# Three-piece parts of the second norm for two token tiles, and an earlier split of the second gate block

### What does this kernel compute?

```python
x = x + gate1 * rmsnorm(merged @ P['w_out'][l], P['g_post_mix'][l])

h2 = rmsnorm(x, P['g_pre_ffn'][l]) * (1 + scale2) + shift2
ff = (jax.nn.silu(h2 @ P['w_ffn_gate'][l]) * (h2 @ P['w_ffn_up'][l])) @ P['w_ffn_down'][l]
x = x + gate2 * rmsnorm(ff, P['g_post_ffn'][l])
```

### What was edited?

The high and low parts of the third and the fifth tile are made in three pieces, chunks 0 to 1, 2 to 3 and 4 to 7, and not in two of four chunks; the first piece's high part is made by ScalarE between its reads of chunks 5 and 6. TensorE's gate and up groups wait for each piece where they reach it. In the plan, the split of the second gate block comes ahead of the fourth tile's `resid`, and not behind the last output group.

```diff
+def turn_pieces(t):
+    return ((0, 2), (2, 4), (4, KD)) if t in (TT // 2, TT - 1) else ((0, 4), (4, KD))
+
+def turn_count(t):
+    return sum(len(turn_pieces(u)) for u in range(t))
+
+def turn_ready(t, k):
+    return turn_count(t) + 1 + [lo <= k < hi for lo, hi in turn_pieces(t)].index(True)
...
             if j == 3:
                 if t == TT - 1:
+                    split_to(ff0 + 2)
                     plan.append(("resid", 3))
                 group("out", m, 1, t, bank=(5, 6, 7, 4, 6)[t])
...
-    split_to(ff0 + 2)
     plan += [("square2", 3), ("resid", 4)]
     split_to(ff0 + 3)
...
+            def turned_hi(t, i):
+                lo, hi = turn_pieces(t)[i]
+                if hi == KD:
+                    act.wait_ge(n2_ea, t + 1)
+                else:
+                    act.wait_ge(n2_ev, turn_count(t) - t + i + 1)
+                nc.scalar.activation(h_hi[:, lo:hi, tok(t)], h32[:, lo:hi, tok(t)], ACT.Copy).then_inc(n2_hid, 1)
...
+                    early = len(turn_pieces(t)) == 3
                     for k in range(4, KD):
                         ins = nc.scalar.activation(h32[:, k, tok(t)], ps[:, 3, (k - 4) * P:(k - 3) * P], ACT.Identity,
                                                    bias=mod[:, 3, k, cnd:cnd + 1], scale=mod[:, 2, k, cnd:cnd + 1])
+                        if early and k == 5:
+                            turned_hi(t, 0)
                     ins.then_inc(n2_ea, 1)
                 elif step[0] == "split2":
                     t = step[1]
-                    for hh in range(2):
-                        act.wait_ge((n2_ev, n2_ea)[hh], t + 1)
-                        nc.scalar.activation(h_hi[:, 4 * hh:4 * hh + 4, tok(t)], h32[:, 4 * hh:4 * hh + 4, tok(t)],
-                                             ACT.Copy).then_inc(n2_hid, 1)
+                    for i in range(len(turn_pieces(t))):
+                        if i or len(turn_pieces(t)) == 2:
+                            turned_hi(t, i)
...
-                    ins.then_inc(n2_ev, 1)
+                        if k + 1 in [hi for _, hi in turn_pieces(t)]:
+                            ins.then_inc(n2_ev, 1)
...
-                    for hh in range(2):
-                        kk = slice(4 * hh, 4 * hh + 4)
-                        dve.wait_ge(n2_hid, 2 * t + hh + 1)
+                    for i, (lo, hi) in enumerate(turn_pieces(t)):
+                        kk = slice(lo, hi)
+                        dve.wait_ge(n2_hid, turn_count(t) + i + 1)
                         nc.vector.tensor_tensor(h_lo[:, kk, tok(t)], h32[:, kk, tok(t)], h_hi[:, kk, tok(t)].bitcast(F32),
                                                 ALU.subtract).then_inc(n2_lod, 1)
...
-                        if kind in ("fg", "fu") and which == 0 and k % 4 == 0:
-                            pe.wait_ge(n2_lod, (5 if h == 0 else 2 * TT - 1) + k // 4)
+                        if kind in ("fg", "fu") and which == 0 and k in (0, 2, 4):
+                            pe.wait_ge(n2_lod, turn_ready(TT // 2 if h == 0 else TT - 1, k))
```

More of the change, by code:

```diff
@@ L2350, in _ @@
                 elif step[0] == "tsum":
-                    dve.wait_ge(n2_lod, 2 * TT)
+                    dve.wait_ge(n2_lod, turn_count(TT))
                     b11, b21, b12, b22 = [h32[:, k:k + 4, half(h)] for h in range(2) for k in (0, 4)]
@@ L2819, in _ @@
                         if t:
-                            pe.wait_ge((n2_ev, n2_ea)[hh], t)
+                            pe.wait_ge((n2_ev, n2_ea)[hh], t if hh else turn_count(t) - t)
                         for kk in range(4):
```

### What did one profiled run look like?

How to read it: one execution, slowest core, us unless ns; L and a number is a source line. 1 busy time by engine, 2 the same in 40 slices (tenths; PEclk the granted TensorE clock), 3 DMA queues, 4 the chain that set the end, 5 groups by cost and what they waited for, 6 DMA issues and landing times.

```text
span 1111.6 us, 18544 instructions
## 1 busy us (share of the span) xinstructions
PE 1095.0 (99%) x7088; PEld 1029.7 (93%) x7088; DVE 805.8 (72%) x1430; ACT 535.2 (48%) x1027; POOL 89.5 (8%) x148
## 2 busy tenths in 40 slices
PE   6999999999999999999999999999999999999997
PEld 4799998889999999999999889999999999888886
DVE  5757987679769688886788547999987777633434
ACT  5534453545564345555553248555555555433431
POOL 2042333000000021010000012000000000000002
PEclk9999999999999999999999999999999999999999
DMA  9675653353611203544266344234322322424112
GB/s 363 242 234 146 184 179 114 115 152 100 73 58 42 73 20 102 184 146 124 78 217 210 103 154 165 76 118 149 115 77 85 125 95 77 133 77 170 57 38 95
DMA packets 42775, 140.74 MB, mean 127 GB/s; under 512 B 9376, under 2 KB 10944, under 8 KB 41152
## 3 DMA queue, kind: packets, MB, share of 16 engines
q1 hardware_dynamic: 38752, 131.64, 37.1%
q0 software_dynamic: 3936, 7.92, 2.3%
HBM read 126.89 MB, written 12.60 MB: 125 GB/s over the span
## 4 chain that ended last, share of the span: by engine, by line
PE 98%; ACT 1%; DMA 1%; DVE 0%; issue 0%; SPq 0%; POOL 0%; POOLq 0%; ACTq 0%
PE ps L2436 30%; PE ps L2437 30%; PE ps L2438 30%; PE ps L2751 1%; PE ps L2766 1%; PE ps L2725 1%; PE ps L2626 1%; PE ps L2628 1%; PE ps L2630 1%; DMA xt<-in_x_sample 1%; PE ps L2692 1%; PE ps L2495 0%; PE ps L2607 0%; PE ps L2726 0%; PE ps L2822 0%; PE ps L2513 0%
## 5 line engine op out<-in xcount | busy, mean ns | idle before, releaser
L2438 PE MATMUL ps<-h_hi,w_lo 128*128 128x320 f32 x880 | 271.9, 309 | 0.0
L2437 PE MATMUL ps<-h_lo,w_hi 128*128 128x320 f32 x688 | 212.6, 309 | 0.0
L2436 PE MATMUL ps<-h_hi,w_hi 128*128 128x320 f32 x624 | 195.5, 313 | 0.0
L2438 PEld LDWEIGHTS ps<-h_hi,w_lo 128*128 128x128 f32 x880 | 165.2, 188 | 0.0
L2436 PE MATMUL ps<-w_hi,h_hi 128*128 128x512 f32 x418 | 164.9, 394 | 0.0
L2438 PE MATMUL ps<-w_hi,h_lo 128*128 128x512 f32 x418 | 162.8, 390 | 0.0
L2437 PE MATMUL ps<-w_lo,h_hi 128*128 128x512 f32 x418 | 162.8, 389 | 0.0
L1719 DVE TENSOR_TENSOR w_lo<-raw,w_hi 128x1024 fp32r<-128x1024 f32 x85 | 102.9, 1221 | 47.2 <-ACT w_hi L1246 46.5
L2437 PEld LDWEIGHTS ps<-h_lo,w_hi 128*128 128x128 f32 x688 | 129.2, 188 | 0.1
L1246 ACT ACTIVATE w_hi<-raw 128x1024 fp32r<-128x1024 f32 x85 | 88.5, 1053 | 65.5 <-PE ps L2438 63.3
L2436 PE MATMUL ps<-h_hi,w_lo 128*128 128x320 f32 x384 | 119.1, 310 | 0.0
(11 more groups left out here) (314 smaller groups left out, 2129.3 us busy)
## 6 DMA issues: line engine op xcount, KB each, us to landing
raw<-in_w_blocks SPq DMA_DIRECT2D x182, 512.0 KB, 4.0
ada<-in_w_first SPq DMA_DIRECT2D x8, 1024.0 KB, 19.4
gdram<-stage SPq DMA_DIRECT2D x8, 640.0 KB, 6.7
gt<-gdram SPq DMA_DIRECT2D x8, 640.0 KB, 5.0
xline<-x SPq DMA_DIRECT2D x5, 512.0 KB, 5.0
x<-xline SPq DMA_DIRECT2D x5, 512.0 KB, 8.1
xt<-in_x_sample SPq DMA_DIRECT2D x4, 512.0 KB, 6.6
vg<-vline POOLq DMA_DIRECT2D x32, 64.0 KB, 3.5
```

What stands on the lines that cost most here:

```text
L2436: nc.tensor.matmul(dst, wh, xh, start=first, stop=False, skip_group_check=resumed)
L2437: nc.tensor.matmul(dst, wh, xl, start=False, stop=False, skip_group_check=resumed)
L2438: return nc.tensor.matmul(dst, wl, xh, start=False, stop=last, skip_group_check=resumed)
```

### How long did it take before?

| what | value |
|---|---|
| median of 3 runs | 1112.24 us (1111.88 to 1113.05) |
| profiled execution: time, span | 1113.42 us, 1111.6 us |
| granted TensorE clock | 0.999 |
| PE (TensorE) busy | 1095.0 us (99%) |
| DVE (VectorE) busy | 805.8 us (72%) |
| ACT (ScalarE) busy | 535.2 us (48%) |
| POOL (GpSimd) busy | 89.5 us (8%) |
| high part of a weight block (ACT L1246, 128x1024) | mean 1053 ns |
| low part of a weight block (DVE L1719, 128x1024) | mean 1221 ns |
| high part of four chunks of a tile (ACT L1701) | median 632 ns |
| low part of four chunks of a tile (DVE L2406) | median 688 ns |

### What was expected?

The prediction took TensorE, busy for 99% of the span, to set the time. The 0.4 us gain is swallowed; +1.3 us of delay less 0.25 us gives about +1.0 us: 1113.2 us, range 1111.5 to 1114.3 us.

### Faster or slower?

Run time stayed within half a per cent, up by 0.13%.

| | before | after |
|---|---|---|
| median of 22 runs | 1112.85 us (1111.88 to 1114.16) | 1114.20 us (1113.47 to 1115.53) |
| ratio to before, 95% interval | | 1.0013 (1.0007 to 1.0019) |
| profiled execution: time, span | 1113.42 us, 1111.6 us | 1115.53 us, 1113.7 us |
| PE, DVE, ACT, POOL busy | 1095.0, 805.8, 535.2, 89.5 us | 1095.4, 806.7, 535.2, 89.9 us |
| granted TensorE clock | 0.999 | 1.000 |

The kernel became 1.35 us slower by the medians; the interval of the ratio is 0.8 to 2.1 us. No engine has more work that would explain it: all busy times agree within 0.9 us, and TensorE's even within 0.4 us. What changed are waits. In the kernel after, the lines have moved: the low part of a weight block is L1745, `resid` is L2416, `split2` on VectorE is L2433, and the three matmuls are L2463 to L2465.

The account below looks back on a forecast made before the run.

Parts of the forecast that it names:

- no clear change as the likeliest class: Whole kernel: time within 0.2% of before, chance 0.87; faster by over 0.2% 0.03, slower by over 0.2% 0.10.
- The gain at the front: First gate group: pieces win about 0.4 us, restart included, swallowed by the wait ahead of the first up group.
- The delays: Fourth tile's residual addition on VectorE starts 1.7 us late; the first up block comes 1.3 to 1.5 us later.
- The 0.3 us that a GpSimd meeting less of VectorE was to give back: Chain from the fourth tile's addition to the first up block: GpSimd meets less of VectorE, giving back 0.3 us.
- the 0.25 us that the pieces win where the second half of the tokens begins: Fifth tile's low part, 695.27 us: pieces win 0.25 us, which remains since TensorE has no later wait.
- The rival named for the slow side: From 696 us on, VectorE passes its 1.7 us and another late fifth-tile scale to TensorE: near 1114.8 us; slower class 0.10.
- the 0.8 us named as the largest gain: If the chain to the first up block has overlooked slack: gain at most 0.8 us, 1111.4 us; faster class 0.03.
- the two waits that it counts: TensorE's waits before the first gate group (about 0.4 us, restart included) and at 695.27 us (0.25 us) could go.

### Why was the prediction right, and which step of it failed?

The forecast was +1.0 us, with no clear change as the likeliest class; measured was +1.35 us (0.8 to 2.1), 1114.20 us. That is inside the range of 1111.5 to 1114.3 us, but only 0.1 us from its upper end. Of the 1.0 us by which the forecast of 1113.2 us fell short, 0.61 us is its base (the median of three runs was 1112.24 us, that of 22 runs 1112.85 us) and the rest the change itself. Up to the first up group the mechanism was the one foretold; how the delay reaches the end was not.

**Main cause.** Making the second gate block's low part ahead of the fourth tile's residual addition on VectorE starts that addition 1.56 us later (5.20 instead of 3.64 us behind a matmul that both kernels have). The squares, GpSimd's power, the fifth tile's residual addition and its transposes hang on it (GpSimd takes the fourth tile's squares, at 684.42 us, ahead of its steps for the fifth tile's addition, from 685.32 us on), and VectorE's sums of the token tiles begin 1.37 us later; TensorE's last matmul comes 1.36 us later. With VectorE's order alone put back and the rest of the change kept, the kernel took 1112.70 us beside 1113.13 us before (ratio 0.9988 to 1.0005): the slowdown is gone. With the earlier split alone and no pieces it took 1114.18 us beside 1113.13 us (ratio 1.0001 to 1.0018): the slowdown is there.

**The gain at the front.** The pieces were to let TensorE start the first gate group 0.4 us earlier, and a wait ahead of the first up group was to swallow that. It started 0.44 us earlier, and the kernel after waits 1.45 us ahead of the first up group.

**The delays.** The addition was forecast 1.7 us late and was 1.56 us late; the first up group was forecast 1.3 to 1.5 us late and was 1.27 us late (12.45 against 11.18 us). The 0.3 us that a GpSimd meeting less of VectorE was to give back are there: the fifth tile's addition came 1.29 us late (9.92 against 8.63 us), and GpSimd's first step for the fourth tile's norm took 0.19 us (684.42 us after) instead of 0.51 us (682.07 us before). That TensorE's wait there is for the first up block's low part was shown by making that part ahead of the fifth tile's residual addition: the wait went, though the kernel then took 1115.37 us beside 1113.13 us, since the addition came later.

**The step that failed** is the last one: the 0.25 us that the pieces win where the second half of the tokens begins would remain, because "no later wait takes it back, since TensorE has none". The gain was there (from 1.27 us late at the up group to 1.04 us at the second half), but 23 us later a gap of 0.45 us opens where the steps are 0.15 us, and takes 0.30 us and a slow restart. The kernel before had no wait there, yet little to spare. ScalarE's copy out of PSUM that TensorE needs (`snap`, L1389; L1374 before) ended at 718.09 us before, and TensorE went on at 718.33 us; after, it ended at 720.20 us and TensorE started 0.14 us later. So the slack was about 0.1 us. ScalarE's and TensorE's lines before, then ScalarE's timeline after:

```profile
717.67 0.42 ACT L1374 ACTIVATE snap<-ps 128x320 f32<-128x320 f32 x1
718.33 0.31 PE L2436 MATMUL ps<-h_hi,w_lo 128*128 128x320 f32 x1
```

```profile
719.24 0.63 ACT L1380 ACTIVATE w_hi<-ssum 128x512 fp32r<-128x512 f32 x1 [0.85 <-DVE ssum L1887]
719.78 0.42 ACT L1389 ACTIVATE snap<-ps 128x320 f32<-128x320 f32 x1
```

The copy stands behind an operand that waits for VectorE's weight sums, and VectorE, without a gap since the sums of the tiles, is as late as those were. A place without a wait can be 0.1 us short of one, as here; the sum should have followed VectorE, 1.37 us late, past the last line of the change, and not TensorE. The rival named for the slow side, VectorE passing its whole 1.7 us and another late scale on to TensorE (1114.8 us), had the right way to the end and the wrong size: 1.37 us came through. Neither its 1114.8 us nor the 0.8 us named as the largest gain is added up in the forecast; the two waits that it counts give 0.65 us.

**Why the pieces bring no clear gain.** With the pieces alone TensorE lost both aimed-at waits and the kernel took 1112.68 us beside 1113.13 us (ratio 0.9985 to 1.0003), which can't be told from no change, nor from a gain of 0.6 us. In the trace its end was 0.13 us later than before: VectorE's sums began 0.16 us later. In all six kernels (before, after, and four with parts of the change or its steps in another order) the end came 409.36 to 409.39 us behind the start of these sums. The Trainium skill, "Perfetto Trace Analysis", section "Optimizing Scalar/DVE Operations", says that breaking up instructions may let work be done sooner where ScalarE and VectorE aren't saturated but cause bubbles elsewhere. The trace agrees for the bubbles (0.43 us less at the first gate group). From the sums on, VectorE has no gap over 0.04 us up to the late gap of TensorE, so in that stretch it is saturated, and what TensorE had won is lost in that gap.

That the late gap is for ScalarE's copy follows from the code and the times. In the code, the product that TensorE starts behind the gap waits for the low part of its operand, which in the full change ended at 716.88 us, and for this copy. TensorE starts 0.14 us behind the copy's end in all four kernels that have the gap, and 0.23 to 0.24 us behind it in the two that don't (the kernel before, and the earlier split alone). The profile names the copy as releaser only in the variant with the up block's low part first (0.44 us). What stays open: no kernel with more room at this place was run, so no run shows that the gain would then last.

### What carries over to other kernels?

A tiny wait on the busiest engine can be the visible end of a chain on another one that has no gap; here taking the wait away brought no gain that could be told from noise, since that chain got no shorter. When a step is put ahead of another on an in-order engine, price what hangs on the one pushed back, and follow the delay to the next place where the engines meet, even if there is no wait there yet. Positions counted from a matmul that all variants share showed changes of 0.1 us where the run times spread over 2 us.

### What did the runs show of the hardware?

GpSimd's steps on a 128x1 column take longer while VectorE runs an operation with two inputs in SBUF. The same step (`tensor_scalar` in `resid`) took 0.27 us in the full change and 1.20 us beside a low part on VectorE, and ended at 684.73 us, 0.12 us behind VectorE's end at 684.61 us. In the kernel before, another such step took 0.51 us in one tile and 1.05 us in the next, and 0.19 us elsewhere:

```profile
682.07 0.51 POOL L1105 TENSOR_SCALAR small<-small 128x1 f32<-128x1 f32 x1 [5.47 <-ACT junk L1678]
...
687.07 1.05 POOL L1105 TENSOR_SCALAR small<-small 128x1 f32<-128x1 f32 x1 [2.59 <-ACT junk L1678]
```

They ended at 682.58 and 688.12 us; the low parts of weight blocks that VectorE was making beside them ended at 682.54 and 688.07 us. So GpSimd was held until VectorE's instruction was through. The Trainium skill, "SBUF — State Buffer", section "SBUF: two separate sides", calls it an exclusive lock on a shared port pair that whoever starts first keeps for the whole instruction; these ends agree. Where one of VectorE's two inputs lay in PSUM (`x<-ps,g`, 675.65 us) a step of GpSimd beside it (L1207) took 0.27 us, as it did with VectorE idle (683.59 us). The lock matters here since GpSimd's power lies on the chain: where the low part was moved next to it, the fifth tile's residual addition came 0.95 us later than in the full change.
